# Order of the attention steps in a two-layer diffusion block (MLA and neighbourhood attention) on Trainium2

## Chip, core and metric

One NeuronCore of one Trainium2 chip. The metric is the device time of one execution in microseconds (us). TensorE (PE) multiplies and transposes into PSUM, ScalarE (ACT) and VectorE (DVE) read PSUM and SBUF, GpSimd (POOL) works on SBUF, SyncE (SP) issues the DMAs.

## What is computed

Two layers over 512 latent and 256 context tokens of width 1024. The mixer of layer 0 is multi-head latent attention with 12 heads (96 wide queries and keys, 64 wide values) beside a Fourier mix; the mixer of layer 1 is neighbourhood attention with 16 heads of 64 and a learned bias. Cut to the attention:

```python
def _mla_q(q_lat, g_cq, w_uq, g_q):            # layer 0
    q = (rms_norm(q_lat, g_cq) @ w_uq).reshape(B, N, A_HEADS, A_QK)
    return rms_norm(q, g_q)
def _mla_kv(kv_lat, k_rope, g_ckv, w_ukv, g_k):
    kv = (rms_norm(kv_lat, g_ckv) @ w_ukv).reshape(B, N, A_HEADS, A_NOPE + A_V)
    k_nope, v = kv[..., :A_NOPE], kv[..., A_NOPE:]
    k = rms_norm(jnp.concatenate([k_nope, k_r], axis=-1), g_k)
    return k, v
s = jnp.einsum('bqhd,bkhd->bhqk', qi, k).astype(jnp.float32) * scale
p = jax.nn.softmax(s, axis=-1).astype(v.dtype)
o = jnp.einsum('bhqk,bkhd->bqhd', p, v)
# layer 1: the same over a window of 8 x 16 neighbours plus the context keys, plus a bias
```

Behind each mixer stand an output projection and a SwiGLU (layer 0) or top-2-of-8 experts (layer 1).

## The kernel before

Every float32 product is taken as three: each operand is split into a high part of reduced precision (written by ACT as a Copy) and a low part (the difference, by DVE or POOL), and `mm3` (L399, its products at L402) issues high x high, high x low, low x high. The program is one instruction stream per engine, written out by hand, with semaphores between them; there is no scheduler, so the order on each engine is that of the code.

Attention goes by pairs of heads: 6 pairs in layer 0 (`pair0`), 8 in layer 1 (`pair1`), the first ones in a loop of two (`pairs`, L904). A pair has a front part (projection of keys, queries and values, norms, rotary part, split into high and low) and then J steps, one for a head and a block of 128 queries: J = 12 in layer 0 (per head four steps with 6 key tiles, two with 2 tiles for the context queries), J = 8 in layer 1 (4 or 5 tiles). A step j is, in this order: scores on TensorE into PSUM slot j % 4 (`scores`); maximum and its negative on DVE (layer 1: scale and bias first, into SBUF); exp with row sum on ACT into `p[j % 2]`; reciprocal of the sum on DVE (`rinv`); product on POOL; transposition on TensorE back into slot j % 4 (`turn`); its high part on ACT (`pt_hi`) and low part on DVE (`pt_lo`); the product with the values on TensorE into columns 768 to 896 of the slot (`values`); evacuation into `mix` on ACT (`out`, L801). `scores(j)` waits until `out(j - 4)` has freed the slot, through the semaphore `oev`.

PSUM has four slots of two banks. In layer 0 the front part has keys in slot 0, queries of head 0 in slot 1, of head 1 in slot 2, key norms and then values in slot 3. In layer 1 the key norm is in slot 0, keys in 1, queries in 2, values in 3, where they are turned again, since they are projected in the other orientation.

TensorE's loop (`att_pe`, L743) is in iteration j: scores(j), values(j - 3), turn(j - 1); in iteration J + 1 the next pair's head (its keys, in layer 0 also the queries of head 0) stands before values(j - 3). ACT's loop (`att_act`, L791) is: out(j - 3), exp(j), pt_hi(j - 1), and in iterations 3, 4, 5 (layer 0) or 1, 3, 5 (layer 1) the high part of one weight of the next pair (`pair_hi`, w_hi). DVE's (`att_dve`) is: maximum and negative of j, pt_lo(j - 2), rinv(j), and in layer 0 the low part of a weight. POOL's (`att_pool`) is the product for j, and in layer 1 half a low weight. What holds scores(j), L752:

```python
            pe.wait_ge(A["oev"], i * J + (j + 1))
```

Front part of layer 0 on DVE (`pair0`, L1708): queries of head 0, reciprocal `rk`, keys of head 0 (two operations, L1724 and L1727), keys of head 1, queries of head 1, both `k_lo`, `rq`, `v_lo`. POOL writes the rotary part of head 1's keys as soon as `rk` is there (L2032) and signals `kr`.

Of the kernel before, what the change touches and what calls it, by code (L numbers as in the profile page):

```python
# [136 lines left out]
def _build(nc, io, ctx):  # L137
# [604 lines left out]

    def att_pe(pe, l, i, before, nxt, head):  # L743

# [46 lines left out]
    def att_act(act, l, i, nxt, head):  # L791
        A = a_sem[l]
# [10 lines left out]

        for j in range(J + 3):
            if j == J + 2 and nxt:
                head(nxt[0])
            if j >= 3:
                out(j - 3)
            if j < J:
                h, b, tiles, nl, _ = steps[j]  # L810
                n = len(tiles) * P
                c = j % 8
                act.wait_ge(A["neg"], i * J + (j + 1))
                act.wait_ge(A["t"], i * J + (j + 1))
# [8 lines left out]
            if 1 <= j <= J:  # L823
                n = len(steps[j - 1][2]) * P
                act.wait_ge(A["t"], i * J + (j + 2))
                act.wait_ge(A["o"], i * J + j)
                act.activation(pt[(j - 1) % npt][0][:, 0:n], slot((j - 1) % 4, 0, n), ACT.Copy
                               ).then_inc(A["hi"], 1)
# [6 lines left out]
    def att_dve(dve, l, i, nxt):  # L835
        A = a_sem[l]
# [11 lines left out]
        for j in range(J + 2):  # L848
# [26 lines left out]
            if j >= 2:  # L875
                turned(j - 2)
            if j < J:
                dve.wait_ge(A["exp"], i * J + (j + 1))
                dve.reciprocal(rinv[:, c:c + 1], rsum[:, c:c + 1]).then_inc(A["inv"], 1)  # L879
            if l == 0 and 3 <= j <= 3 + 2 and nxt:  # L880
                pair_lo(dve, l, *nxt, ROLE_ORDER[j - 3])
# [58 lines left out]
    def _(pe):  # L940
# [120 lines left out]
        def queries0(i, h):  # L1061
            for a, b in pieces(T):
                for kc in range(2):
                    o = (h * 2 + kc) * P
                    ins = mm3(pe, slot(1 + h, a, b), [w[0][:, o:o + P] for w in (whi, wlo)],
                              [x[:, kc, a:b] for x in cq], kc == 0, kc == 1)
            return ins

        def head0(i):
# [5 lines left out]
            for a, b in pieces(T):  # L1075
                ins = mm3(pe, slot(0, a, b), [w[1][:, 0:P] for w in (whi, wlo)], [x[:, a:b] for x in ckv],
                          True, True)
# [4 lines left out]
        def pair0(i, nxt):  # L1082
# [112 lines left out]
        def pair1(i, nxt):  # L1195
# [9 lines left out]
            pe.wait_ge(lo_ready[2], i + (u[2] + LO0 + 1))  # L1205
            project(2, 3, T, range(KC)).then_inc(used[2], 1)
            pe.wait_ge(A["qsq"], i + 1)
            for b in range(4):
                ins = pe.matmul(slot(2, 1000 + b * 2, 1002 + b * 2), sqq1[:, b * P:(b + 1) * P], half2[:, :],
                                start=True, stop=True)  # L1210
            ins.then_inc(A["rq"], 1)

            def before(j):
                if j == 0:
                    pe.wait_ge(A["klo"], i + 1)
                    pe.wait_ge(A["qlo"], i + 1)
# [9 lines left out]

            att_pe(pe, 1, i, before, nxt, head1)

# [123 lines left out]
    def _(act):  # L1352
# [59 lines left out]
        def head0(i):  # L1412
            A, u = a_sem[0], AT["pr0"].u
            act.wait_ge(used[1], i + (u[1] + USED0 + 1))
            act.activation(sqk0[:, :], slot(0, 0, T), ACT.Square).then_inc(A["ksq"], 1)

        def pair0(i, nxt):
            A, u = a_sem[0], AT["pr0"].u
            act.wait_ge(A["qm"], i + 1)
            act.activation(sqq0[:, 0, :], slot(1, 0, T), ACT.Square).then_inc(A["qsq"], 1)  # L1420
            act.wait_ge(A["qx"], i * 2 + 1)
# [6 lines left out]
            act.wait_ge(used[2], i + (u[2] + USED0 + 1))  # L1428
            act.activation(rqs[:, 0:12], slot(3, 1000, 1012), ACT.Sqrt, bias=eps[:, 1:2]).then_inc(A["rqs"], 1)
            act.activation(v0[0][:, :, :], slot(3, 0, T), ACT.Copy).then_inc(A["vhi"], 1)  # L1430
            for h in range(2):
                act.wait_ge(A["kx"], i * 2 + (h + 1))
                if h == 0:
                    act.wait_ge(A["kd"], i + 1)
                act.activation(k0[0][:, h, :], kx0[h][:, :], ACT.Copy).then_inc(A["khi"], 1)
            act.wait_ge(A["qx"], i * 2 + 2)
# [63 lines left out]
        def pair1(i, nxt):  # L1500
# [117 lines left out]
    def _(dve):  # L1618
# [89 lines left out]
        def pair0(i, nxt):  # L1708
            A, u = a_sem[0], AT["pr0"].u

            def queries(h):
                dve.wait_ge(A["qsq"], i * 2 + (h + 1))
                dve.tensor_tensor(qx0[h][:, :], slot(1 + h, 0, T), csg[:, :], ALU.mult).then_inc(A["qx"], 1)

# [4 lines left out]
            dve.wait_ge(A["rk"], i + 1)  # L1719
            for h in range(2):  # L1720
                rows = slice(h * 64, h * 64 + 64)
                if h:
                    dve.wait_ge(A["kr"], i + 1)
                dve.scalar_tensor_tensor(out=kx0[h][0:64, :], in0=slot(0, 0, T)[rows, :], scalar=gcol[rows, 4:5],  # L1724
                                         in1=rk0[rows, :], op0=ALU.mult, op1=ALU.mult).then_inc(A["kx"], 1)
                if h == 0:
                    dve.tensor_tensor(kx0[0][64:128, :], krope[0:64, :], rk0[0:64, :], ALU.mult).then_inc(A["kd"], 1)  # L1727
            queries(1)
            for h in range(2):
# [5 lines left out]
            dve.wait_ge(A["vhi"], i + 1)  # L1735
            dve.tensor_tensor(v0[1][:, :, :], slot(3, 0, T), v0[0][:, :, :].bitcast(F32), ALU.subtract
                              ).then_inc(A["vlo"], 1)
            dve.wait_ge(A["rqd"], i + 1)
            att_dve(dve, 0, i, nxt)

# [90 lines left out]
        def pair1(i, nxt):  # L1831
# [12 lines left out]
            for h in range(2):  # L1844
# [4 lines left out]
            dve.reciprocal(rq[:, 0:8], rqs[:, 0:8]).then_inc(A["rqd"], 1)  # L1849
            dve.wait_ge(A["vhi"], i + 1)  # L1850
            dve.tensor_tensor(v1[1][:, :, :], slot(3, 0, T), v1[0][:, :, :].bitcast(F32), ALU.subtract
                              ).then_inc(A["vlo"], 1)
            dve.wait_ge(A["rqd"], i + 1)
            att_dve(dve, 1, i, nxt)

# [161 lines left out]
    def _(pool):  # L2017
# [3 lines left out]
        def pair0(i, nxt):  # L2021
# [234 lines left out]
```

## Time and profile before

| | |
|---|---|
| runs | 2555.55, 2558.95, 2564.67 us, median 2558.95 |
| profiled execution | 2559.43 us, its span 2557.6 us |
| TensorE busy (records) | 2344.2 us, 92% |
| weight loads | 1976.7 us, 77% |
| DVE, ACT, POOL busy | 1431.1, 1218.1, 284.9 us |
| granted TensorE clock, mean | 0.943 |

In the rows, PE is TensorE's products, the bracket at a row's end is the idle time of the engine ahead of it and what ended it, and PEclk is the granted clock as a share of 2.4 GHz. Attention of layer 0 lies from 205.5 to 597 us of the span, that of layer 1 from 1340 to 1823 us.

### The profile page before, as it was taken

To read this page: it belongs to the slowest core of one execution; us is meant where nothing else is said; L and a number is where in the kernel's file an instruction comes from. 1 tells how busy PE (TensorE), PEld (TensorE's weight loads), DVE (VectorE), ACT (ScalarE), POOL (GpSimd) and SP (SyncE) were. 2 spreads that over 40 slices of the span, in tenths; PEclk is the share of its full clock that TensorE was granted. 3 is DMA by queue.
4 is the path that set the end of the run, shared out by engine and by line. 5 is a ranking of instruction groups with operands and counts; after the bars stand their busy time and mean duration, and the time that the engine had idled before them with its cause. 6 is when DMAs were issued, how large, how long until landed. Compare 5 with 4: busy or idle time off the path is not lost. (4 is left out here: it accounts for less than half of the span.)

```text
span 2557.6 us, 32589 instructions
## 1 busy us (share of the span) xinstructions
PE 2344.2 (92%) x12520; PEld 1976.7 (77%) x12520; DVE 1431.1 (56%) x1973; ACT 1218.1 (48%) x1791; POOL 284.9 (11%) x225
## 2 busy tenths in 40 slices
PE   7987888889999999999998888888787999999997
PEld 2736777777699999989957778788676888888786
DVE  1245555554334443333344555545527999999897
ACT  2324445443243432323244444444336777777776
POOL 0002323331000000000002222222100000000000
PEclk9998888889999999999998988888888999999999
DMA  8052000003132432433241110012009999999997
GB/s 339 25 197 83 9 6 3 0 26 124 74 124 102 155 130 109 173 148 148 99 162 40 39 39 39 39 39 89 1 25 372 357 355 381 375 364 367 375 363 263
DMA packets 41431, 393.82 MB, mean 154 GB/s; under 512 B 5424, under 2 KB 5680, under 8 KB 11952
## 3 DMA queue, kind: packets, MB, share of 16 engines
q1 hardware_dynamic: 37696, 378.91, 38.2%
q0 software_dynamic: 3600, 13.11, 2.0%
q8 instruction: 85, 1.39, 0.2%
q14 instruction: 50, 0.41, 0.0%
HBM read 381.52 MB, written 11.53 MB: 154 GB/s over the span
## 5 line engine op out<-in xcount | busy, mean ns | idle before, releaser
L590 DVE TENSOR_TENSOR w_lo<-raw,w_hi 128x1024 fp32r<-128x1024 f32 (+1 forms) x181 | 211.0, 1171 | 364.1 <-ACT w_hi L585 364.1
L1964 DVE TENSOR_TENSOR w_lo<-raw,w_hi 128x1024 fp32r<-128x1024 f32 x302 | 362.2, 1222 | 27.7 <-ACT w_hi L1581 18.6
L585 ACT ACTIVATE w_hi<-raw 128x1024 fp32r<-128x1024 f32 (+2 forms) x202 | 200.5, 998 | 340.6 <-PE ps L402 325.0
L1581 ACT ACTIVATE w_hi<-raw 128x1024 fp32r<-128x1024 f32 x302 | 319.0, 1060 | 72.5 <-PE ps L402 54.3
L891 POOL TENSOR_TENSOR p<-p,rinv 128x768 f32<-128x768 f32 (+2 forms) x136 | 158.5, 1165 | 1256.9 <-DVE rinv L879 1256.9
L402 PE MATMUL ps<-xm_hi,w_hi 128*128 128x384 f32 x704 | 238.6, 339 | 0.3 <-issue 0.3
L402 PE MATMUL ps<-xm_hi,w_lo 128*128 128x384 f32 x704 | 235.4, 334 | 0.0
L402 PE MATMUL ps<-xm_lo,w_hi 128*128 128x384 f32 x704 | 235.3, 334 | 0.0
L402 PE MATMUL ps<-w_hi,xq_hi 128*128 128x512 f32 (+1 forms) x576 | 223.5, 388 | 1.4 <-DVE xq_lo L1956 1.4
L402 PE MATMUL ps<-w_hi,xq_lo 128*128 128x512 f32 (+1 forms) x576 | 215.8, 375 | 0.0
L402 PE MATMUL ps<-w_lo,xq_hi 128*128 128x512 f32 (+1 forms) x576 | 215.5, 374 | 0.0
L402 PE MATMUL ps<-pt_hi,v_hi 128*128 128x128 f32 x624 | 174.5, 280 | 8.2 <-DVE pt_lo L845 8.2
L402 PE MATMUL ps<-pt_lo,v_hi 128*128 128x128 f32 x624 | 178.1, 285 | 0.0
L402 PE MATMUL ps<-pt_hi,v_lo 128*128 128x128 f32 x624 | 177.5, 284 | 0.0
L769 PE MATMUL ps<-consts,p 128*128 128x128 f32 x624 | 112.2, 316 | 70.0 <-POOL p L891 68.5
L402 PE MATMUL ps<-xn_hi,w_hi 128*128 128x512 f32 (+1 forms) x416 | 148.8, 358 | 9.6 <-DVE w_lo L590 5.2
L801 ACT ACTIVATE mix<-ps 64x128 f32 (+1 forms) x136 | 36.9, 271 | 237.4 <-PE ps L402 237.3
L402 PE MATMUL ps<-xn_lo,w_hi 128*128 128x512 f32 (+1 forms) x416 | 145.0, 349 | 0.0
L402 PE MATMUL ps<-xn_hi,w_lo 128*128 128x512 f32 (+1 forms) x416 | 144.0, 346 | 0.0
L769 PEld LDWEIGHTS ps<-consts,p 128*128 128x128 f32 x624 | 77.9, 159 | 81.6 <-POOL p L891 81.6
L402 PEld LDWEIGHTS ps<-xm_hi,w_hi 128*128 128x128 f32 x704 | 132.2, 188 | 7.6 <-issue 6.5
L402 PEld LDWEIGHTS ps<-pt_hi,v_hi 128*128 128x128 f32 x624 | 126.5, 203 | 12.6 <-DVE pt_lo L845 12.3
(311 smaller groups left out, 5427.5 us busy)
## 6 DMA issues: line engine op xcount, KB each, us to landing
raw<-stream SPq DMA_DIRECT2D x168, 1536.0 KB, 8.5
raw_e<-stream SPq DMA_DIRECT2D x33, 1536.0 KB, 9.7
mod_e<-stream SPq DMA_DIRECT2D x15, 1536.0 KB, 10.2
mod_x<-stream SPq DMA_DIRECT2D x10, 1536.0 KB, 11.9
biasb<-bias SPq DMA_DIRECT2D x8, 896.0 KB, 4.5
res<-xT SPq DMA_DIRECT2D x1, 3072.0 KB, 10.6
raw<-fourier SPq DMA_DIRECT2D x2, 1536.0 KB, 13.4
raw<-stream SPq DMA_DIRECT2D x6, 512.0 KB, 3.6
```

Source lines behind the costliest of these rows:

```text
L402: ins = pe.matmul(out, w[a], x[b], start=first and n == 0, stop=last and n == 2, skip_group_check=skip)
L585: act.activation(whi[r][:, 0:cols], src, ACT.Copy).then_inc(hi_ready[r], 1)
L590: dve.tensor_tensor(wlo[r][:, 0:cols], src, whi[r][:, 0:cols].bitcast(F32), ALU.subtract).then_inc(lo_ready[r], 1)
L769: ins = pe.transpose(slot(j % 4, n * P, (n + 1) * P), p[j % 2][:, n * P:(n + 1) * P], ident[:, :])
L801: act.activation(mix[h * 64:(h + 1) * 64, ds(i, 1), b * P:(b + 1) * P], slot(j % 4, 768, 896)[h * 64:(h + 1) * 64, :], ACT.Copy).then_inc( ...
L891: pool.tensor_tensor(p[j % 2][:, 0:n], p[j % 2][:, 0:n], rinv[:, j % 8:j % 8 + 1].broadcast_to([P, n]), ALU.mult).then_inc(A["p"], 1)
L1581: act.activation(ring_hi[r][:, :], raw_e[s][:, u % 3, :], ACT.Copy).then_inc(ring_hi_ready[r], 1)
L1964: dve.tensor_tensor(ring_lo[r][:, :], raw_e[s][:, u % 3, :], ring_hi[r][:, :].bitcast(F32), ALU.subtract).then_inc(ring_lo_ready[r], 1)
```

## The change

Four parts. (1) In both layers TensorE's loop runs to J + 4: turn(j - 2) and values(j - 4), the first four scores in iterations 0 to 3, later ones at the end of their iteration; the next pair's head stands before the last values. ACT's loop is out(j - 4), pt_hi(j - 2), exp(j). (2) In layer 1 the scores of steps 0 and 1 stand inside the value projection (after six of its eight k), the sums for the query norm after two; the turning of the values comes after scores 2, their copy, high and low part stand inside the first two iterations of ACT and DVE. (3) In layer 0, k and the queries of head 0 swap slots 0 and 1. (4) In layer 0 the keys of head 0 are split before head 1's keys are computed, `k_lo` of head 1 and `v_lo` stand inside the first two iterations of DVE, and POOL's product waits for `kd` and not for `rk`. Its core:

```diff
-        for j in range(J + 3):
-            if j < J:
+        early = 4
+        if first:
+            first(scores)
+            early = 3
+        for j in range(J + 4):
+            if j < early and not (first and j < 2):
                 before(j)
                 scores(j)
-            if j == J + 1 and nxt:
+            if first and j == 2:
+                behind()
+            if j == J + 3 and nxt:
                 head(nxt[0])
-            if j >= 3:
-                values(j - 3)
-            if 1 <= j <= J:
-                turn(j - 1)
-
...
-        for j in range(J + 3):
-            if j == J + 2 and nxt:
+        for j in range(J + 4):
+            if j == J + 3 and nxt:
                 head(nxt[0])
-            if j >= 3:
-                out(j - 3)
+            if j >= 4:
+                out(j - 4)
+            if 2 <= j <= J + 1:
+                n = len(steps[j - 2][2]) * P
+                act.wait_ge(A["t"], i * J + (j + 1))
+                act.wait_ge(A["o"], i * J + (j - 1))
+                act.activation(pt[j % npt][0][:, 0:n], slot((j - 2) % 4, 0, n), ACT.Copy).then_inc(A["hi"], 1)
...
-                    ins = mm3(pe, slot(1 + h, a, b), [w[0][:, o:o + P] for w in (whi, wlo)],
+                    ins = mm3(pe, slot(2 * h, a, b), [w[0][:, o:o + P] for w in (whi, wlo)],
...
-            project(2, 3, T, range(KC)).then_inc(used[2], 1)
+            project(2, 3, T, range(2))
...
+            project(2, 3, T, range(2, 6))
+
+            def first(scores):
+                pe.wait_ge(A["klo"], i + 1)
+                pe.wait_ge(A["qlo"], i + 1)
+                scores(0)
+                scores(1)
+                project(2, 3, T, range(6, KC)).then_inc(used[2], 1)
+
+            def behind():
+                pe.wait_ge(A["vc"], i + 1)
+                for tb in range(6):
+                    ins = pe.transpose(slot(3, tb * P, (tb + 1) * P), sq1[:, tb * P:(tb + 1) * P], ident[:, :])
+                ins.then_inc(A["vt"], 1)
...
+            keys(0)
+            dve.tensor_tensor(kx0[0][64:128, :], krope[0:64, :], rk0[0:64, :], ALU.mult).then_inc(A["kd"], 1)
+            keys_lo(0)
+            dve.wait_ge(A["kr"], i + 1)
+            keys(1)
+            queries(1)
...
+            def idle(j):
+                if j == 0:
+                    dve.wait_ge(A["vhi"], i + 1)
+                    dve.tensor_tensor(v0[1][:, :, :], slot(3, 0, T), v0[0][:, :, :].bitcast(F32), ALU.subtract
+                                      ).then_inc(A["vlo"], 1)
+                if j == 1:
+                    keys_lo(1)
...
-            pool.wait_ge(A["rk"], i + 1)
-
+            pool.wait_ge(A["kd"], i + 1)
```

The first place is ACT in a pair of layer 1, about iterations 2 to 5: `p` is an exp, `pt_hi` the high part of a transposition, `mix` an evacuation, `w_hi` the next pair's weight. Before:

```order
L801 ISA [waits a1_o]
L801 ACTIVATE mix_116<-ps 64x128
L821 ACTIVATE p_1_124,rsum<-p_1_124,nneg 128x512 [waits a1_t,a1_neg]
L825 REGISTER_ALU
L827 ACTIVATE pt_0_hi<-ps 128x640 [waits a1_o,a1_t]
L585 ACTIVATE w_hi_58<-raw_55 128x1024 [waits used0,raw_full0]
L801 ISA [waits a1_o]
L801 ACTIVATE mix_116<-ps 64x128
L821 ACTIVATE p_0_123,rsum<-p_0_123,nneg 128x512 [waits a1_t,a1_neg]
L825 REGISTER_ALU
L827 ACTIVATE pt_1_hi<-ps 128x512 [waits a1_o,a1_t]
```

After:

```order
L835 ACTIVATE p_0_123,rsum<-p_0_123,nneg 128x640 [waits a1_t,a1_neg]
L820 REGISTER_ALU
L822 ACTIVATE pt_1_hi<-ps 128x640 [waits a1_o,a1_t]
L835 ACTIVATE p_1_124,rsum<-p_1_124,nneg 128x512 [waits a1_t,a1_neg]
L585 ACTIVATE w_hi_58<-raw_55 128x1024 [waits used0,raw_full0]
L810 ISA [waits a1_o]
L810 ACTIVATE mix_116<-ps 64x128
L820 REGISTER_ALU
L822 ACTIVATE pt_0_hi<-ps 128x640 [waits a1_o,a1_t]
L835 ACTIVATE p_0_123,rsum<-p_0_123,nneg 128x512 [waits a1_t,a1_neg]
L810 ISA [waits a1_o]
L810 ACTIVATE mix_116<-ps 64x128
```

The evacuation for a step stood ahead of an exp and now stands behind it, and behind the weight where there is one.

The second place is DVE in a pair of layer 0, from the keys to the first maximum: `kx` are the keys of a head, `qx` the queries of head 1. Before:

```order
L1724 SCALAR_TENSOR_TENSOR kx_0_111<-ps,consts,rk_110 64x768 [waits a0_rk]
L1727 TENSOR_TENSOR kx_0_111<-krope,rk_110 64x768
L1724 SCALAR_TENSOR_TENSOR kx_1_115<-ps,consts,rk_110 64x768 [waits a0_kr]
L1712 REGISTER_ALU
L1713 TENSOR_TENSOR qx_1_109<-ps,csg 128x768 [waits a0_qsq]
L1731 TENSOR_TENSOR k_lo<-kx_0_111,k_hi 128x768 [waits a0_khi]
L1731 TENSOR_TENSOR k_lo<-kx_1_115,k_hi 128x768 [waits a0_khi]
L1734 RECIPROCAL rq<-rqs 128x12 [waits a0_rqs]
L1736 TENSOR_TENSOR v_lo<-ps,v_hi 128x768 [waits a0_vhi]
L853 REGISTER_ALU [waits a0_rqd]
L856 TENSOR_REDUCE nmax<-ps 128x1 [waits a0_s]
L858 TENSOR_SCALAR nneg<-nmax,rq 128x1 [waits a0_max]
```

After:

```order
L1744 SCALAR_TENSOR_TENSOR kx_0_111<-ps,consts,rk_110 64x768 [waits a0_rk]
L1753 TENSOR_TENSOR kx_0_111<-krope,rk_110 64x768
L1749 TENSOR_TENSOR k_lo<-kx_0_111,k_hi 128x768 [waits a0_khi]
L1744 SCALAR_TENSOR_TENSOR kx_1_115<-ps,consts,rk_110 64x768 [waits a0_kr]
L1734 REGISTER_ALU
L1735 TENSOR_TENSOR qx_1_109<-ps,csg 128x768 [waits a0_qsq]
L1759 RECIPROCAL rq<-rqs 128x12 [waits a0_rqs]
L861 REGISTER_ALU [waits a0_rqd]
L864 TENSOR_REDUCE nmax<-ps 128x1 [waits a0_s]
L866 TENSOR_SCALAR nneg<-nmax,rq 128x1 [waits a0_max]
L1765 TENSOR_TENSOR v_lo<-ps,v_hi 128x768 [waits a0_vhi]
L888 RECIPROCAL rinv<-rsum 128x1 [waits a0_exp]
```

The first `k_lo` moved ahead of head 1's keys, the second one and `v_lo` behind a maximum.

## Rows read from the trace of the kernel before

**Rows 1.** Busy time of each engine in both attention stages, layer 0 and layer 1.
```profile
core 0: us, PE busy (x) PEld busy (x) DVE busy (x) ACT busy (x) POOL busy (x), PEclk, DMA share, GB/s
205.50:597.00 391.50, 327.91 (x2171) 294.58 (x2171) 221.77 (x365) 195.11 (x375) 121.34 (x90) 0.87 0.04 13
1340.00:1823.00 483.00, 428.05 (x2603) 385.51 (x2601) 252.16 (x448) 197.82 (x364) 125.22 (x106) 0.89 0.11 44
```

**Rows 2.** Timeline, second pair of layer 0, keys to first transposition: start, length, engine, line, operation.
```profile
286.09 1.80 POOL L2032 TENSOR_TENSOR kx<-krope,rk 128x768 f32<-128x768 f32 x1 [5.36 <-DVE rk L1718]
...
287.09 1.62 DVE L1727 TENSOR_TENSOR kx<-krope,rk 64x768 f32<-64x768 f32 x1
...
290.67 1.82 DVE L1731 TENSOR_TENSOR k_lo<-kx,k_hi 128x768 fp32r<-128x768 f32 x2
...
291.65 1.28 ACT L817 ACT_TABLE_LOAD   x1
...
291.81 0.79 PE L402 MATMUL ps<-k_hi,q_hi 128*128 128x512 f32 x1 [4.40 <-issue]
...
295.37 0.99 ACT L817 ACTIVATE p<-ps,nneg,rq 128x768 f32<-128x768 f32 x1 [2.44 <-DVE nneg L858]
...
298.25 1.54 PE L769 MATMUL ps<-consts,p 128*128 128x128 f32 x6 [2.23 <-POOL p L891]
```

**Rows 3.** Timeline, the same pair: first values, then two steps of six tiles.
```profile
303.79 0.33 PE L402 MATMUL ps<-pt_hi,v_hi 128*128 128x128 f32 x1 [0.46 <-DVE pt_lo L845]
...
317.19 0.50 PE L402 MATMUL ps<-k_hi,q_hi 128*128 128x512 f32 x1 [0.21 <-ACT mix L801]
...
318.54 0.96 DVE L856 TENSOR_REDUCE nmax<-ps 128x1 f32<-128x768 f32 x1 [0.24 <-PE ps L402]
...
319.79 0.99 ACT L817 ACTIVATE p<-ps,nneg,rq 128x768 f32<-128x768 f32 x1 [0.26 <-DVE nneg L858]
...
320.53 0.47 PE L402 MATMUL ps<-k_hi,q_hi 128*128 128x512 f32 x1
```

**Rows 4.** Timeline, end of that pair: last evacuation and TensorE's next work.
```profile
341.07 0.27 ACT L801 ACTIVATE mix<-ps 64x128 f32 x1
...
341.47 1.12 PE L1088 MATMUL ps<-sqk,consts 128*128 128x512 f32 x2 [0.99 <-ACT mix L801]
```

**Rows 5.** Timeline, third pair of layer 1, first maximum to last transposition.
```profile
1483.46 0.47 DVE L865 SCALAR_TENSOR_TENSOR p<-ps,rq,biasb 128x256 f32<-128x256 f32 x1
...
1485.27 0.72 ACT L821 ACTIVATE p<-p,nneg 128x512 f32<-128x512 f32 x1 [1.41 <-DVE nneg L873]
...
1487.45 1.12 PE L769 MATMUL ps<-consts,p 128*128 128x128 f32 x4 [4.85 <-POOL p L891]
...
1493.19 0.31 PE L402 MATMUL ps<-pt_hi,v_hi 128*128 128x128 f32 x1
...
1496.58 0.56 PE L402 MATMUL ps<-k_hi,q_hi 128*128 128x256 f32 x1
...
1500.95 0.44 PE L402 MATMUL ps<-k_hi,q_hi 128*128 128x384 f32 x1
...
1502.13 0.62 DVE L865 SCALAR_TENSOR_TENSOR p<-ps,rq,biasb 128x384 f32<-128x384 f32 x1 [0.33 <-PE ps L402]
...
1504.17 0.44 PE L402 MATMUL ps<-k_hi,q_hi 128*128 128x384 f32 x1
...
1504.22 0.83 ACT L821 ACTIVATE p<-p,nneg 128x640 f32<-128x640 f32 x1
...
1505.53 1.04 ACT L585 ACTIVATE w_hi<-raw 128x1024 fp32r<-128x1024 f32 x1
...
1512.97 0.62 PE L769 MATMUL ps<-consts,p 128*128 128x128 f32 x4
```

**Rows 6.** Busy time and clock: layer 0 until the clock fell; layer 1 behind the pause.
```profile
370.20:379.90 9.70, 8.98 (x76) 8.40 (x75) 6.49 (x13) 4.82 (x12) 3.02 (x3) 1.00 0.00 0
1487.50:1499.00 11.50, 10.89 (x50) 10.60 (x50) 6.98 (x17) 6.49 (x12) 5.51 (x5) 0.50 0.00 0
```

More of the change, by code:

```diff
@@ L741, in operands, with att_pe @@
         return (q0, k0, v0, p0, pt0, mix0) if l == 0 else (q1, k1, v1, p1, pt1, mix1)
-    def att_pe(pe, l, i, before, nxt, head):
+    def att_pe(pe, l, i, before, nxt, head, first=None, behind=None):
         A = a_sem[l]
@@ L778, in values, with att_act @@
             ins.then_inc(A["o"], 1)
-        for j in range(J + 3):
-            if j < J:
+        early = 4
[4 more added lines that the diff above has]
+            if j < early and not (first and j < 2):
                 before(j)
                 scores(j)
-            if j == J + 1 and nxt:
+            if first and j == 2:
+                behind()
+            if j == J + 3 and nxt:
                 head(nxt[0])
-            if j >= 3:
-                values(j - 3)
-            if 1 <= j <= J:
-                turn(j - 1)
-    def att_act(act, l, i, nxt, head):
+            if j >= 4:
+                values(j - 4)
+            if 2 <= j <= J + 1:
+                turn(j - 2)
+            if early <= j < J:
+                before(j)
+                scores(j)
+    def att_act(act, l, i, nxt, head, values_hi=lambda j: None):
         A = a_sem[l]
@@ L822, in att_act @@
                                    accum_out=rsum[:, c:c + 1]).then_inc(A["exp"], 1)
[L823 to L828, printed above, removed]
+            values_hi(j)
             if l == 0 and 3 <= j <= 3 + 2 and nxt:
@@ L833, in att_act, with att_dve @@
                 pair_hi(act, l, *nxt, ROLE_ORDER[j // 2])
-    def att_dve(dve, l, i, nxt):
+    def att_dve(dve, l, i, nxt, values_lo=lambda j: None, idle=lambda j: None):
         A = a_sem[l]
@@ L876, in att_dve @@
                 turned(j - 2)
+            idle(j)
             if j < J:
@@ L1075, in head0 @@
             for a, b in pieces(T):
-                ins = mm3(pe, slot(0, a, b), [w[1][:, 0:P] for w in (whi, wlo)], [x[:, a:b] for x in ckv],
+                ins = mm3(pe, slot(1, a, b), [w[1][:, 0:P] for w in (whi, wlo)], [x[:, a:b] for x in ckv],
                           True, True)
@@ L1225, in before @@
                     pe.wait_ge(A["vlo"], i + 1)
-            att_pe(pe, 1, i, before, nxt, head1)
+            att_pe(pe, 1, i, before, nxt, head1, first, behind)
         head1(0)
@@ L1414, in head0 @@
             act.wait_ge(used[1], i + (u[1] + USED0 + 1))
-            act.activation(sqk0[:, :], slot(0, 0, T), ACT.Square).then_inc(A["ksq"], 1)
+            act.activation(sqk0[:, :], slot(1, 0, T), ACT.Square).then_inc(A["ksq"], 1)
         def pair0(i, nxt):
@@ L1419, in pair0 @@
             act.wait_ge(A["qm"], i + 1)
-            act.activation(sqq0[:, 0, :], slot(1, 0, T), ACT.Square).then_inc(A["qsq"], 1)
+            act.activation(sqq0[:, 0, :], slot(0, 0, T), ACT.Square).then_inc(A["qsq"], 1)
             act.wait_ge(A["qx"], i * 2 + 1)
@@ L1429, in pair0 @@
             act.activation(rqs[:, 0:12], slot(3, 1000, 1012), ACT.Sqrt, bias=eps[:, 1:2]).then_inc(A["rqs"], 1)
+            act.wait_ge(A["kx"], i * 2 + 1)
+            act.wait_ge(A["kd"], i + 1)
+            act.activation(k0[0][:, 0, :], kx0[0][:, :], ACT.Copy).then_inc(A["khi"], 1)
             act.activation(v0[0][:, :, :], slot(3, 0, T), ACT.Copy).then_inc(A["vhi"], 1)
[L1431 to L1435, printed above, removed]
+            act.wait_ge(A["kx"], i * 2 + 2)
+            act.activation(k0[0][:, 1, :], kx0[1][:, :], ACT.Copy).then_inc(A["khi"], 1)
             act.wait_ge(A["qx"], i * 2 + 2)
@@ L1712, in queries @@
                 dve.wait_ge(A["qsq"], i * 2 + (h + 1))
[L1713 removed]
+                dve.tensor_tensor(qx0[h][:, :], slot(2 * h, 0, T), csg[:, :], ALU.mult).then_inc(A["qx"], 1)
             dve.wait_ge(A["o"], i * 12 + NPT[0])
@@ L1719, in pair0, with keys, keys_lo @@
             dve.wait_ge(A["rk"], i + 1)
-            for h in range(2):
+            def keys(h):
                 rows = slice(h * 64, h * 64 + 64)
-                if h:
-                    dve.wait_ge(A["kr"], i + 1)
-                dve.scalar_tensor_tensor(out=kx0[h][0:64, :], in0=slot(0, 0, T)[rows, :], scalar=gcol[rows, 4:5],
+                dve.scalar_tensor_tensor(out=kx0[h][0:64, :], in0=slot(1, 0, T)[rows, :], scalar=gcol[rows, 4:5],
                                          in1=rk0[rows, :], op0=ALU.mult, op1=ALU.mult).then_inc(A["kx"], 1)
[L1726 to L1729, printed above, removed]
+            def keys_lo(h):
                 dve.wait_ge(A["khi"], i * 2 + (h + 1))
```

42 lines of the change are left out of this document (20 added, 22 removed).

## Prediction

> **What bounds the kernel now.** I read four views. First the two attention stages as wholes [rows 1]: together they are 874.5 us of the span of 2557.6, TensorE has records in 756.0 of them, and the change touches nothing outside. So there are 118.5 us of TensorE idle time, plus what the lower clock costs (granted 0.87 and 0.89). Then one pair of layer 0, from its keys to its first transposition [rows 2]: TensorE stands still for 4.40 us ahead of the first scores and for 2.23 us ahead of the first transposition, each time at the end of a chain DVE, ACT, POOL. Then the steps after it [rows 3], where it waits 0.2 to 0.5 us, and the pair's end [rows 4]: 0.99. In layer 1 [rows 5] one pause dominates, 4.85 us ahead of the first transposition. Last the clock [rows 6]: the 4.85 us pause drops TensorE to its lower level (1.2 GHz, shown as 0.50) for 11.5 us.
>
> I write S, T, V for a step's scores, transposition and values on TensorE, E for its exp, O for its evacuation (L801), H for the high half of the turned p (L827).
>
> **What does not change.** From V0 on, TensorE's own order is the same in both kernels: V(j-4), T(j-2), S(j). New is that S2 stands ahead of T0 and S3 ahead of T1 (in layer 0), that S0 and S1 of layer 1 stand inside the value projection, and that the next pair's head comes after V(J-2) instead of ahead of it. No instruction and no table load is added. The larger change is on ACT: an iteration was O(j-3), E(j), H(j-1) and is O(j-4), H(j-2), E(j). E(j) no longer waits for V(j-3). But S(j+1) needs its PSUM slot from O(j-3), which now stands behind E(j) and behind the w_hi of that iteration.
>
> **Layer 0, first scores.** Now POOL's kx (286.09, 1.80 us) and DVE's kx half (287.09) overlap, and DVE's takes 1.62 against 0.91 for one of the two k_lo of twice the rows [rows 2]. It ends at 0.82 us past POOL's end, so I take the two as excluding each other. With POOL's behind `kd`, DVE's ends at 287.95, ACT's k_hi runs 288.0 to 288.84, POOL 288.0 to 289.8, and k_lo of head 0 waits for POOL: 289.8 to 290.7. S0 starts at 290.85 instead of 291.81, **-0.96**. If k_lo does not wait, it is 0.9 earlier still; if it loses another POOL length, 1.8 later: bounds -1.9 and +0.8. S1 and S2 follow to 296.85 at the lower clock (2.1 each, as S0 and S1 took). The second chain is ACT's: keys 1 to 291.65, queries 1 to 292.6, q_hi to 293.5, table load 1.28, E0 at 294.78 instead of 295.37. On to rinv (+1.12), POOL (+0.24, 1.47): T0 at 297.65 instead of 298.25, **-0.6**. DVE's v_lo (0.90) now stands between nneg and rinv of step 0, and E0 (1.1 us) covers it; k_lo of head 1 waits for POOL's p until 297.6 and delays rinv 1 by 0.1. T1 comes at 300.3 to 300.85 with S3 before it, H0 and pt_lo end at 300.7, V0 starts at 301.5 instead of 303.79 [rows 3], **-2.3**.
>
> **Layer 0, the steps.** One loop will tie S(j) to S(j+1): nmax and nneg 1.25 from the end of S(j) to E (318.54 to 319.79), E 0.99 to ACT's next, O 0.27 (also in [rows 4]), and about 0.1 of hand-over: 2.6, with S itself 1.3, **3.9** for a step of six tiles [rows 3]. Now S7 to S8 takes 3.34 (317.19 to 320.53). A step of two tiles takes about 3.0 in the loop and is bound by TensorE's own work. Carried through the twelve steps: V0 -2.3, S7 at 314.1 instead of 317.19 (-3.1: in steps 4 to 6 E no longer waits for V), S8 at 318.0 instead of 320.53 (-2.5, a new wait of 1.5 for O4), T of step 11 -1.4.
>
> **Layer 0, the end.** V10 (0.62) ahead of the head hides the head's wait of 0.3, and ACT's square of the keys runs before the last O instead of between the last two, so TensorE's 0.99 becomes 0.5 [rows 4]. The last O comes at 338.4 instead of 341.07, 2.65 us earlier. Everything to the next pair's reciprocal hangs on it. **Layer 0: 5 x -2.65 - 1.4 = -14.7.**
>
> **Layer 1, start.** S0 stands after six of the eight k of the value projection, at 1478.0 in the pair of [rows 5]; the low parts it needs are there by then. S0 ends at 1478.95, and as now E0 follows 1.8 us after DVE's first operation (1483.46, 1485.27): 1480.8, and p0 ready at 1482.9. TensorE does the last two k, S2 and the values' transpositions, T0 at 1483.55 instead of 1487.45, **-3.9**. T1 waits for p1 (rinv 1484.7, POOL 0.25 + 1.25): 1486.3, a pause of 2.1. v_lo stands ahead of step 2 on DVE until 1486.4, pt_lo of step 0 ends at 1489.0, V0 at 1489.1 instead of 1493.19, **-4.1**, after a pause of 1.2.
>
> **Layer 1, the steps.** The same loop: scale, add, maximum and nneg 2.09 (1502.13 to E at 1504.22), E 0.83, O 0.27, hand-over 0.1 and S 0.98: **4.3 us for five tiles, 3.9 for four**, against 3.22 now (1500.95 to 1504.17) [rows 5]. In iterations 3 and 5 the w_hi (1.04) stands in it too: S4 waits 1.7 us for O0, S6 waits 2.3 for O2. S4 at 1493.3 (before 1496.58), S5 1497.2 (1500.95), S6 1502.6 (1504.17), T7 1512.2 (1512.97). With V6 ahead of the head the pair comes out **-0.93**. All this with the upper clock. The last pair has no w_hi: -2.9. **Layer 1: 7 x -0.93 - 2.9 = -9.4.**
>
> **The clock.** One pause of 4.85 becomes pauses of 2.1, 1.2, 1.7, 0.9, 2.3 and 1.5 with short work between. The row that speaks for a loss: the clock fell at 379.9 after a stretch in which TensorE was busy for 9.0 of 9.7 us [rows 6]; so it falls more easily here. And from 1487.5 it stayed low for 11.5 us with TensorE busy in 10.9 of them. A step then took 4.37 (1496.58 to 1500.95) instead of 3.22. In a loop with pauses only S's share (0.7) lands in full, the rest in part: low from T1 to S5, it costs 0.7 for S4, 0.7 for S5 and 0.6 of V1, **+2.0** a pair, 8 x 2.0 = +16. The least price is 0 (the pauses swallow it), the largest is the second rival's. In layer 0 the two pauses of 1.5 ahead of S8 and S9 may do the same; at the same 2.0, in three of six pairs, **+6**.
>
> **Sum.** -14.7 - 9.4 + 16 + 6 = -2.1 on the profiled execution's 2559.4 (its span and 1.8 around it), which lies 0.5 above the median of the runs. **I forecast 2557**, no change; own range 2549 to 2568. 0.3%, 7.7 us, is about what a measurement of this kernel tells from no change.
>
> **Rivals.** (1) **The clock holds.** In layer 1 the level is low now only behind the pause of 4.85 us, and the longest pause left there is 2.3. Then the sum is -14.7 - 9.4 = -24: **2535**; with a part of the pairs dropping, up to 2551. It needs the clock low in fewer than seven of the eleven stretches charged above. Against it: 379.9 [rows 6]. Chance 0.34. (The Trainium skill, "TensorE: Matmul & The Clock Gate", HAM oscillation, ties the loss of the clock to long idle gaps of TensorE between short pieces of work. By that rule this rival is the likely one, at 2535; the fall at 379.9, after no such gap, is the row that does not agree.) (2) **Slower: O behind E in layer 1.** The loop of 4.3 us, with w_hi 5.3, leaves TensorE 1 to 2 us idle in each of the last four steps; if it takes nearly unbroken work to bring the level back (10.9 of 11.5 us did it late [rows 6]), it stays low until the next head. With every step from S4 to V6 at the low price the head starts 6.6 us later than now: 7 x 6.6 = +46, with layer 0 at -14.7 + 6 = -8.7, **2597**. If it is low only from S7 on, +2.9 a pair, 7 x 2.9 = +20: **2571**. It decides from +1.1 a pair on, and passes 0.3% at +2.3. Against it: now the level comes back in every pair, and by S5 at the latest. Chance 0.28. (3) **DVE's k_lo does not wait for POOL** in layer 0. S0 is then 0.9 and T0 0.75 earlier, 6 x 0.75 = 4.5 off the sum: **2553**. Against it: the 1.62 us at 287.09 [rows 2]. Chance 0.04.
>
> **Numbers.** Forecast 0.34, first rival 0.34, second 0.28, third 0.04; the forecast and the third, which differ by one term, hold 0.38 and are the likeliest. Of that, 0.03 lies past each bound of 7.7 us. Faster by over 0.3%: 0.34 + 0.03 = 0.37; within: 0.32; slower: 0.28 + 0.03 = 0.31. Cases of both signs hold most of it, so the range for 8 in 10 leaves out only the ends of the two rivals: 2534 (below it the clock would have to gain something) to 2585 (above it the clock is low in most steps of layer 1).
>
> **What would show it.** In the profile after: the first scores in layer 0 about 1 us earlier relative to the reciprocal's end, k_lo right after POOL's kx, T0 0.6 earlier; in layer 1 S0 and S1 inside the value projection, no pause above 2.5, and S waiting for ACT's mix where before hardly any did (well over 1 us at S4 and S6). A pair of layer 0 should take about 62.5 instead of 65.2, one of layer 1 60.6 with the clock at 1.00, 62 to 64 otherwise. Wrong it is if S4 and S6 of layer 1 wait for something else, if the mean granted clock of layer 1 rises above 0.95, or if it falls below 0.85.

## The result, and the profile after

The changed kernel takes **2578.07 us** (median of six runs, 2570.41 to 2588.09) beside 2560.09 for the kernel before (six runs, 2555.55 to 2564.67): ratio **1.0061, interval 1.004 to 1.0083**. It is slower, where no change (2557, by itself 2549 to 2568) had been forecast; it lies inside the wide range (2534 to 2585) and in the second rival's field (2571 to 2597). The profiled execution took 2578.4 us, 19.0 more than the one before.

Where the 19 us are, by the start of the first operation behind each stage (the split of `mix` into high and low). Layer 0 ends at 583.5 instead of 599.7, **-16.2**. Layer 1, from the first key norm to that split, takes 1330.2 to 1841.2 = 511.0 us instead of 1343.3 to 1823.8 = 480.5, **+30.5**. The stages between and behind, which the change does not touch, took 3.1 and 1.5 us more; what made these 4.6 I did not find, but over all the traces of this case these two stages take from 743.6 to 748.3 us and from 733.3 to 740.5.

First the page of the kernel after, the slices of its span: TensorE and its clock.

```profile
PE   7987888889999999999998899999787999999997
...
PEclk9998999999999999999998878868888999999999
```

A slice is 64.4 us, so slices 21 to 29 hold layer 1's attention. There the granted clock goes down to 0.6. The same stages as in [rows 1], in exact windows: layer 0 to its end, and layer 1.

```profile
205.00:583.50 378.50, 313.01 (x2185) 280.87 (x2186) 221.16 (x366) 199.53 (x382) 118.81 (x90) 0.92 0.04 14
1330.20:1841.20 511.00, 463.31 (x2587) 420.64 (x2585) 252.26 (x448) 195.89 (x365) 125.20 (x106) 0.82 0.11 41
```

To compare pairs, the windows from the first key norm of pair 1 to the last one of pair 8, seven pairs of layer 1 with the same 2315 TensorE records, of before:

```profile
205.00:599.70 394.70, 329.84 (x2185) 296.23 (x2186) 222.19 (x366) 196.69 (x381) 121.34 (x90) 0.87 0.04 13
1343.30:1773.70 430.40, 381.79 (x2315) 342.87 (x2314) 220.76 (x392) 176.77 (x323) 116.05 (x98) 0.89 0.12 48
```

and of after:

```profile
1330.20:1792.40 462.20, 422.38 (x2315) 383.24 (x2314) 220.79 (x392) 176.00 (x323) 116.03 (x98) 0.81 0.12 45
```

This is the reading that decides the case. The seven pairs became 31.8 us longer, and yet TensorE is idle for **less** of them: 430.4 - 381.8 = 48.6 us before, 462.2 - 422.4 = 39.8 after. Its busy time grew by 40.6 us with the same work. The clock says why: a mean of 0.89 over 430.4 us means 2 x 0.11 x 430.4 = 95 us at the lower level, 0.81 over 462.2 means 176 us; of the 81 more, half, 40, is lost as work that takes twice as long. The steps were reordered as meant, and the pauses became shorter in sum; the time at the lower level nearly doubled. ("Level" is TensorE's granted clock, 1.00 or 0.50 in the rows.)

Layer 0 shows the reverse. Idle time is unchanged (394.7 - 329.8 = 64.9, 378.5 - 313.0 = 65.5), busy time is 16.8 us shorter, and the clock rose from 0.87 to 0.92.

What TensorE waited for in layer 1, after (in us, times, longest):

```profile
PE ps L769 <- POOL p L901: 18.6, 8, 2.4
PE ps L402 <- ACT mix L810: 18.1, 25, 2.1
PE ps L402 <- DVE pt_lo L853: 10.2, 12, 1.2
```

and before:

```profile
PE ps L769 <- POOL p L891: 46.8, 26, 4.9
PE ps L402 <- DVE pt_lo L845: 3.8, 8, 0.8
PE ps L402 <- ACT mix L801: 3.2, 7, 0.5
```

One long wait a pair (4.85 us for POOL's p [rows 5]) is now 2.35, and 15 us of waits for the evacuation came in its place. The timeline of TensorE in the third pair of layer 1, after, with its pauses in brackets (T0, T1, V0, S4, S6):

```profile
1475.77 0.60 PE L769 MATMUL ps<-consts,p 128*128 128x128 f32 x4
...
1478.72 0.97 PE L769 MATMUL ps<-consts,p 128*128 128x128 f32 x5 [2.35 <-POOL p L901]
...
1481.43 0.48 PE L402 MATMUL ps<-pt_hi,v_hi 128*128 128x128 f32 x1 [0.46 <-DVE pt_lo L853]
...
1485.73 0.58 PE L402 MATMUL ps<-k_hi,q_hi 128*128 128x256 f32 x1 [0.38 <-ACT mix L810]
...
1497.13 0.69 PE L402 MATMUL ps<-k_hi,q_hi 128*128 128x384 f32 x1 [2.11 <-ACT mix L810]
```

ACT ahead of that S6 (1497.13): exp, the weight's high part, and only then the evacuation that frees the slot.

```profile
1495.05 0.83 ACT L835 ACTIVATE p<-p,nneg 128x640 f32<-128x640 f32 x1 [3.08 <-PE ps L769]
...
1495.88 1.04 ACT L585 ACTIVATE w_hi<-raw 128x1024 fp32r<-128x1024 f32 x1
1496.83 0.25 ACT L810 ACTIVATE mix<-ps 64x128 f32 x1
```

And the level in the three stretches of this pair:

```profile
1478.70:1492.40 13.70, 12.84 (x58) 12.15 (x59) 8.00 (x19) 6.26 (x14) 6.84 (x6) 0.52 0.00 0
1492.40:1496.90 4.50, 2.62 (x22) 2.38 (x21) 2.74 (x6) 1.85 (x4) 0.85 (x2) 0.88 0.00 0
1496.90:1517.00 20.10, 19.87 (x88) 19.39 (x89) 6.87 (x14) 5.38 (x14) 6.59 (x6) 0.51 0.32 124
```

The level falls with T1's pause, comes back between 1492.4 and 1493, and falls again within S6's pause of 2.11 us. Then it stays low for 20 us in which TensorE has records in 19.87 of 20.10, through the rest of the pair and into the next one's head. Before, the same pair fell once, behind the 4.85 us [rows 6].

Layer 0, second pair, for the details that the prediction named (all 2.8 us earlier, by the pair ahead):

```profile
285.32 1.81 POOL L2066 TENSOR_TENSOR kx<-krope,rk 128x768 f32<-128x768 f32 x1 [7.40 <-DVE kx L1753]
...
286.21 1.73 DVE L1749 TENSOR_TENSOR k_lo<-kx,k_hi 128x768 fp32r<-128x768 f32 x1 [0.97 <-ACT k_hi L1449]
...
288.07 0.79 PE L402 MATMUL ps<-k_hi,q_hi 128*128 128x512 f32 x1 [4.88 <-DVE k_lo L1749]
...
295.05 0.55 PE L769 MATMUL ps<-consts,p 128*128 128x128 f32 x3 [2.12 <-POOL p L901]
...
314.85 0.50 PE L402 MATMUL ps<-k_hi,q_hi 128*128 128x512 f32 x1 [1.27 <-ACT mix L810]
```

k_lo, 0.91 us without POOL beside it [rows 2], takes 1.73 and ends at 287.94, 0.8 after POOL's operation (287.13): as if it had begun only when that one ended. The first k_lo of all six pairs takes 1.73 here.

### The profile page after: what moved, and what is told of

The parts are those of the page before. It is cut to its first block and busy times, and to the rows that moved or that the text cites. A ratio compares the mean times of both kernels' runs of the same rounds, so it can differ in the third digit from the quotient of the medians.

```text
span 2576.5 us, 32591 instructions
## 1 busy us (share of the span) xinstructions
PE 2369.0 (92%) x12520; PEld 2000.7 (78%) x12520; DVE 1430.8 (56%) x1973; ACT 1219.8 (47%) x1791; POOL 281.8 (11%) x225
## 5 line engine op out<-in xcount | busy, mean ns | idle before, releaser
L1999 DVE TENSOR_TENSOR w_lo<-raw,w_hi 128x1024 fp32r<-128x1024 f32 x302 | 362.5, 1223 | 27.0 <-ACT w_hi L1603 16.8
L402 PE MATMUL ps<-pt_hi,v_hi 128*128 128x128 f32 x624 | 187.9, 301 | 10.7 <-DVE pt_lo L853 10.5
L402 PE MATMUL ps<-pt_lo,v_hi 128*128 128x128 f32 x624 | 192.1, 308 | 0.0
L402 PE MATMUL ps<-pt_hi,v_lo 128*128 128x128 f32 x624 | 191.9, 307 | 0.0
L402 PE MATMUL ps<-k_hi,q_hi 128*128 128x512 f32 (+2 forms) x248 | 102.3, 413 | 61.2 <-ACT mix L810 33.6
L402 PEld LDWEIGHTS ps<-pt_hi,v_hi 128*128 128x128 f32 x624 | 140.6, 225 | 14.2 <-DVE pt_lo L853 14.2
L402 PEld LDWEIGHTS ps<-pt_lo,v_hi 128*128 128x128 f32 x624 | 140.5, 225 | 0.0
L402 PEld LDWEIGHTS ps<-pt_hi,v_lo 128*128 128x128 f32 x624 | 140.4, 225 | 0.0
```

The source lines that it names most:

```text
L402: ins = pe.matmul(out, w[a], x[b], start=first and n == 0, stop=last and n == 2, skip_group_check=skip)
L1999: dve.tensor_tensor(ring_lo[r][:, :], raw_e[s][:, u % 3, :], ring_hi[r][:, :].bitcast(F32), ALU.subtract).then_inc(ring_lo_ready[r], 1)
```

## The experiments

Theory (A): layer 1 loses by TensorE's level, and what makes it fall so often is the evacuation behind exp and w_hi. Rivals: (B) the early scores or TensorE's new order cost something by themselves; (C) the waits for the evacuation cost as waits, and the low level is only their sign.

**Each layer alone.** One kernel keeps the change in layer 0 and has layer 1's front part, ACT's and TensorE's loop as before; the other the reverse.

```diff
 def att_pe(...):                       # the same in att_act
+        if l == 1:                     # second kernel: l == 0
+            for j in range(J + 3):     # loop of the kernel before
+                ...
+            return
```

> Layer 1 as before in all its parts, layer 0 as changed. If the two layers add up, as the traces say (layer 0 ended 16.2 us earlier, layer 1 took 33.6 longer), this gives 2560 - 16 = 2544 us, range 2540 to 2549. If layer 0's gain is bought with something later (a clock that starts layer 1 or the MLP otherwise), it is above 2552.

Measured 2547.44 beside 2556.45, ratio 0.9964 (0.995 to 0.9978): -9.0, inside the range. Its trace has layer 0 end at 583.4, as in the changed kernel, but only a part of these 16 us arrives: the stage between takes 745.1 us (743.6 before), layer 1 480.8 (480.5), what stands behind it 736.6 (733.8). Why is open.

> Layer 0 as before, layer 1 as changed. If the layers add up: 2560 + 34 = 2594 us, range 2586 to 2602. If the loss needs both, it is below 2580.

Measured 2585.88 (2573.67 to 2593.03), ratio 1.0108 (1.0079 to 1.0138): +29.4. The median lies just below the lower end that I had given (2586). The sum, +20.4, agrees with the +18.0 of the changed kernel: layer 0's part gains, layer 1's loses, and they add. In its trace layer 1 takes 500.6 us, with the same instructions as the 511.0 of the changed kernel; the clock there is 0.85 instead of 0.82. So one trace of this layer 1 can lie some 10 us from another.

**ACT's order alone.** Everything of the change stays, except that ACT's loop is O(j-3), E(j), H(j-1) as before; in layer 1, in layer 0, and in both.

```diff
-        for j in range(J + 4):
-            ...
-            if j >= 4:
-                out(j - 4)
-            ...                        # pt_hi(j - 2), then exp(j)
+        for j in range(J + 3):
+            ...
+            if j >= 3:
+                out(j - 3)
+            ...                        # exp(j), then pt_hi(j - 1)
```

> The changed kernel, only ACT's loop of layer 1 in its old order: out(j - 3), exp(j), pt_hi(j - 1). Theory (evacuation behind exp and w_hi holds the scores four steps later): the waits of the scores for mix go, the early start of the first steps (about 4 us a pair) stays, and the level comes back sooner: 2515 to 2535 us. Rival (the early scores themselves cost: the pauses of 2.3 us ahead of the second transposition drop the clock): layer 1 stays slow, 2565 us or more.

Measured 2522.88 beside 2556.45, ratio 0.9868 (0.9854 to 0.9882). Layer 1 falls from 511.0 to 457.2 us. Rival B falls: with all of the early scores and TensorE's new order, and with T1's pause of 2.4 us still there, this is 34 us faster than the kernel before. Its seven pairs, and its waits in layer 1:

```profile
1329.90:1739.20 409.30, 374.12 (x2314) 336.16 (x2313) 220.71 (x392) 176.15 (x323) 116.03 (x98) 0.92 0.13 51
```

```profile
PE ps L769 <- POOL p L934: 21.7, 18, 2.4
PE ps L402 <- DVE pt_lo L886: 12.5, 15, 1.2
PE ps L402 <- ACT mix L810: 3.2, 7, 0.5
```

The waits for `mix` are back at 3.2; the clock is 0.92 and TensorE's busy time 48 us shorter than in the changed kernel, and its idle time only 4.6 us (35.2 for 39.8).

> The changed kernel, only ACT's loop of layer 0 in its old order. Theory: in layer 0 the late evacuation cost 1.5 us in two steps and gave some back in steps 4 to 6, so this lies within 6 us of the changed kernel's 2578. Rival (layer 0's gain of 16 us comes from exp that no longer waits for the values): 2590 us or more.

Measured 2568.34, ratio 1.0046 (1.0032 to 1.006). By medians 10 us better than the changed kernel, outside what I had expected; by ratios 4, with intervals that overlap. The trace has layer 0 end at 575.9 instead of 583.5, and its layer 1, the same as in the changed kernel, takes 504.5 us instead of 511.0. So in layer 0 too the new order of ACT costs some 5 to 9 us (all six traces with the old order there end it between 574.8 and 578.4, the six with the changed one between 583.2 and 583.9), and the gain there comes from the rest of the change; between the front part and TensorE's order no run tells.

> The changed kernel with ACT's loop of both layers in its old order; all else as changed. If the two gains found so far add (layer 1's order took 55 us off the changed kernel, layer 0's 10), this gives 2513 us, range 2508 to 2518, and is the fastest of all. If they do not add, it stays at 2523.

Measured 2521.86, ratio 0.9856 (0.9838 to 0.9874), 9 us short of the sum of the two. Layer 0 ends at 578.4, 4.8 us earlier than with layer 1's order alone (583.2), and layer 1 takes 457.6. So by the traces layer 0's order gave some 5 us here, and of the 10 that I had added 6.5 stand in the trace in layer 1, which that edit does not touch. What is left of the 9 us stays open.

**The weight's high part.** In the changed kernel, w_hi of layer 1 moves from behind exp in iterations 1, 3, 5 to ahead of exp in 2, 4, 6. The evacuation still stands behind exp.

```diff
+            if l == 1 and j in (2, 4, 6) and nxt:
+                pair_hi(act, l, *nxt, ROLE_ORDER[j // 2 - 1])
             if j < J:
                 ...                    # exp(j)
-            if l == 1 and j in (1, 3, 5) and nxt:
-                pair_hi(act, l, *nxt, ROLE_ORDER[j // 2])
```

> The changed kernel, only the three w_hi of a layer 1 pair moved from behind exp(1), exp(3), exp(5) to behind pt_hi(0), pt_hi(2), pt_hi(4), so that they no longer stand between exp and the next out. Theory by the sum: two waits of scores for mix get 1 us shorter in seven pairs, 14 us, and with less pause the level comes back sooner: 2550 to 2566 us. Rival (exp itself ahead of out is what holds the scores): 2570 us or more.

Measured 2544.22, ratio 0.9946 (0.9927 to 0.9965): 34 us back by the medians, 29 by the ratios, more than expected, from the place of three operations of 1.04 us a pair. In the trace layer 1 takes 477.4 us. Its waits are what speaks against rival C:

```profile
PE ps L402 <- ACT mix L810: 21.2, 25, 1.4
PE ps L769 <- POOL p L901: 18.6, 8, 2.4
```

TensorE waits **longer** for `mix` than in the changed kernel (21.2 for 18.1), but never more than 1.4 us at once instead of 2.1. The seven pairs have 0.90 instead of 0.81, 383.2 us busy instead of 422.4, and idle time of 45.6 instead of 39.8. More waiting, 33 us less time.

**Two parts that were small or unproved.** With ACT's loops as before in both layers, POOL's keys in layer 0 wait for the reciprocal as before (`kd` to `rk`); and, in another kernel, layer 1's front part is as before (no early scores).

```diff
-            pool.wait_ge(A["kd"], i + 1)
+            pool.wait_ge(A["rk"], i + 1)
```

```diff
-            project(2, 3, T, range(2))
+            project(2, 3, T, range(KC)).then_inc(used[2], 1)
...
-            def first(scores):
-                ...
-                scores(0)
-                scores(1)
-                project(2, 3, T, range(6, KC)).then_inc(used[2], 1)
```

> As e5, but POOL's product of the keys waits for rk again instead of kd. My step said that DVE and POOL exclude each other there; then DVE's second half of the keys is 0.8 us later but k_lo no longer waits 0.9 for POOL, and the two nearly cancel: within 3 us of e5. If kd is what makes the early first scores: 4 to 6 us above e5.

Measured 2520.55, ratio 0.9853 (0.9837 to 0.987) beside 2521.86: whether POOL starts before or after DVE's second half of the keys does not show in the time, which fits with the two excluding each other either way.

> As e5, but the front part of layer 1 as before: scores 0 and 1, the turning and the splitting of the values all behind the whole value projection. Theory (the early start is worth about 4 us in each of 8 pairs, and the 4.85 us pause comes back): 2540 to 2552 us. Rival (most of e3's gain is the clock, not the early start): within 12 us of e5.

Measured 2545.82, ratio 0.996 (0.9947 to 0.9974). The early scores are worth 24 us. Without them layer 1 takes 481.1 us, as before (480.5): TensorE's new order alone gives nothing there.

**The level by itself.** In the changed kernel no wait is taken away and none is shortened; TensorE gets products that nobody reads (96 columns of the identity into PSUM columns that are free) ahead of the waits of layer 1.

```diff
+        FILL = {("t", 1): 14, ("v", 0): 8, ("s", 4): 11, ("s", 5): 6, ("s", 6): 15, ("s", 7): 10}
+        def fill(what, j):
+            for _ in range(FILL.get((what, j), 0) if l == 1 else 0):
+                a = 0 if what == "s" else 896
+                pe.matmul(slot(j % 4 if what == "s" else 0, a, a + 96), ident[:, :], ident[:, 0:96], start=True, stop=True)
...
+            fill("s", j)               # ahead of scores(j); "t" ahead of turn(j), "v" of values(j)
             pe.wait_ge(A["oev"], i * J + (j + 1))
```

> The changed kernel, with matmuls that nobody reads put into TensorE's pauses of layer 1 (each 96 columns of the identity into columns of PSUM that are free): 14 ahead of T1's wait, 8 ahead of V0's, 11, 6, 15 and 10 ahead of the waits of S4, S5, S6 and S7. They add no wait and shorten none. Theory (the changed kernel loses by the clock: short pauses followed by long work at the lower level, seven pairs of layer 1 at 0.81 with 40 us more of TensorE time): the level stays up through most of layer 1, its granted clock is above 0.93, and the 40 us come back in good part: 2545 to 2560 beside 2578, although the pauses' chain (E, O, S) is as it was. Rival (the waits for O cost by themselves, and the level is only their sign; or the added work costs more than it brings): 2578 or more, with a granted clock as now or with the idle time moved elsewhere.

Measured 2569.91, ratio 1.0036 (1.002 to 1.0052): not the 2545 to 2560 of the theory. The level did hold, at 1.00 in all but 3.4 us of layer 1, and yet layer 1 took 501.4 us. The trace told why: a filler took 0.23 us (14 of them 3.26 us), the 64 of a pair 14.7 us, more than the pauses of the changed kernel (39.8 / 7 = 5.7), and the waits for p were gone altogether: the fillers had become the bound. So the run did not tell A from C, and I sized them anew:

```diff
-        FILL = {("t", 1): 14, ("v", 0): 8, ("s", 4): 11, ("s", 5): 6, ("s", 6): 15, ("s", 7): 10}
+        FILL = {("t", 1): 9, ("v", 0): 5, ("s", 4): 6, ("s", 5): 3, ("s", 6): 9, ("s", 7): 5}
```

> As the kernel with fillers on the changed one, with fewer: 9 ahead of T1's wait, 5 ahead of V0's, 6, 3, 9 and 5 ahead of those of S4 to S7. There each of the 64 a pair took 0.23 us, 14.7 us a pair, about twice the pauses of this kernel at the upper level (T1 2.1, V0 1.2, S4 1.7, S5 0.9, S6 2.3, S7 and on 1.5), so they stood in TensorE's way: layer 1 was at 1.00 in all but 3 us, and yet took 501.9 us instead of 511.0. Now they take 37 x 0.23 = 8.5 us, no more than the pauses of the chain E, O, S. Theory (what layer 1 lost is the level, and the steps themselves are as the sum without the clock said, 480.5 - 9.4 = 471): the level still holds and layer 1 takes 470 to 482 us, in all 2540 to 2552. Rival (the steps cost more than the sum said, whatever the level): the level holds, and layer 1 takes 490 us or more, 2557 or more in all. If the level falls again in most pairs, the run says nothing between the two.

Measured **2544.82**, ratio 0.9953 (0.9939 to 0.9966). Its seven pairs:

```profile
1330.60:1758.00 427.40, 406.36 (x2834) 368.62 (x2832) 220.82 (x392) 173.89 (x323) 116.21 (x98) 1.00 0.13 49
```

Layer 1 takes 476.2 us instead of 511.0. The instructions of the change are all there, in their order; some 60 us of useless work were added (7 x 8.5), and the time fell by 33 us (by the ratios 28). TensorE still waits 20.6 us there behind its fillers, never more than 0.8 at once, so they hardly stand in its way. Rival C falls, and the price of the level is measured: **34.8 us in layer 1** of the profiled execution. The same layer 1 took 500.6 and 504.5 us in the kernels with layer 1's change alone and with ACT's old order in layer 0; against these the price is 24.4 and 28.3. The three lengths go with the time at the lower level, 150, 164 and 184 us.

**The same on the best kernel** (that with POOL's keys behind `rk`), with fillers at the two pauses left, T1 and V0: first 16 and 8, then 10 and 5.

```diff
+        FILL = {("t", 1): 16, ("v", 0): 8}       # then {("t", 1): 10, ("v", 0): 5}
```

> The kernel with both of ACT's loops in the order of before (2520.6 measured), with matmuls that nobody reads ahead of T1's wait (16) and V0's (8) in layer 1, the two pauses that are left there. Theory: the stretches at the lower level in layer 1 (some 65 to 89 us in all, half of them given back if it stays up) go for the most part: 2490 to 2510, granted clock of the seven pairs above 0.96. Rival (the level falls for something other than these two pauses, or the fillers delay T1 and V0): 2520 or more.

Measured 2506.14, ratio 0.9789 (0.9764 to 0.9814).

> As the kernel with fillers on the best one, with 10 ahead of T1's wait instead of 16, and 5 ahead of V0's instead of 8: in that run T1 came 0.1 us behind its last filler and V0 without a pause, so some of them stood in the way. Theory: the level still holds in nearly all of layer 1, and up to 9 x 0.23 = 2 us a pair come back, less what the pauses need: 2494 to 2504 beside 2506.1. Rival (the two pauses are only just short enough with the larger fillers): the level falls in several pairs again, 2508 to 2520.

Measured **2499.2**, ratio **0.9772** (0.9758 to 0.9787), the fastest of all: 58.6 us below the kernel before; it computes all that the reference does. One stretch of about 10 us at the lower level is left in its layer 1. Its seven pairs:

```profile
1323.10:1714.40 391.30, 376.88 (x2525) 337.98 (x2524) 220.66 (x392) 176.18 (x323) 116.30 (x98) 0.99 0.14 53
```

## Why the prediction was wrong

- **Layer 0, first scores and transposition: right; the total in part by luck.** S0 came at 288.07 (288.05 with the 2.8 us by which the pair is earlier), T0 at 295.05 (294.85), V0 at 298.11 (298.7); k_lo's 1.73 us fit with its waiting for POOL, as I took it, so the third rival falls. The second pair takes 62.4 us (62.5 had been said, 65.2 before). The sum was -14.7, the trace has -16.2. But the sum had no gain of the level in it, and the trace shows all of the gain as shorter work (busy -16.8, idle time +0.6). How much of it the level gave is open: with layer 0's change alone the level was low for 68 us of layer 0 instead of 58, and layer 0 was as short. And by the run of that kernel only 9.0 of the 16 us reach the whole time.
- **Layer 0, the clock: wrong, +6 that did not come.** S8 and S9 wait 1.27 and 1.28 us for O (1.5 had been said), but the level stayed at 1.00 through them. What I had not put in the sum is that the level comes out better here: its low stretch in the second pair went from about 285 to 300 before to 284 to 291 after, and the time at the low level in layer 0 from 102 to 58 us.
- **Layer 1, the start: right.** T1's pause was 2.35 (2.1), S0 and S1 stand inside the value projection. T0 at 1475.77 and V0 at 1481.43 are where they had been said to be (1483.55 and 1489.1, less the 7.8 us by which this pair is earlier). The early scores' gain is what the experiment without them shows, 24 us.
- **Layer 1, the steps: the mechanism right, the gain too large.** S6 waits 2.11 us for O2 behind exp and w_hi (2.3 had been said); S4 waits only 0.38 for O0 where 1.7 had been said, as the work ahead of it ran at the lower level. With the level at 1.00 throughout, in the kernel with the smaller fillers, a pair takes 427.4 / 7 = 61.1 us (60.6 had been said). But against before that is 476.2 - 480.5 = -4.3 in layer 1, where the sum had -9.4; no run isolates the other 5 us.
- **Layer 1, the clock: the step that failed.** The term was +2.0 a pair, +16 in all. It charged one low stretch, from T1 to S5, and in the third pair that one came as said: about 1479 to 1492.4. It charged nothing behind S6's pause, and that pause dropped the level again, for 20.1 us. Measured against the kernel with the level held, the level costs 34.8 / 8 = **4.4 a pair**, or 3.1 and 3.5 by the two other traces of the same layer 1. The one stretch was itself priced somewhat low: with ACT's old order only T1's and V0's pauses are left, and fillers there take layer 1 from 457.6 to 435.0 us, 2.8 a pair. (These are means: from pair to pair the time at the lower level goes from some 7 to some 41 us.) With the measured terms the changes are -16.2 - 4.3 + 34.8 = +14.3, with the 4.6 outside the stages 18.9. One of the signs of being wrong that the prediction names came too: the mean granted clock of layer 1 is 0.82, below 0.85, and a pair takes 462.2 / 7 = 66.0 us where 62 to 64 had been said.
- **The second rival was the case**, between its two ends (2571 and 2597), though not in its first form: the level did come back between the two pauses. Its +2.9 and +6.6 are the change of a whole pair against before, and the measured one is 31.8 / 7 = +4.5.
- **The first rival's ground** (the longest pause left is 2.3 us, so the clock holds) fell: the level dropped with pauses of 2.35 and 2.11 us. I had tied that rival to a rule of the Trainium skill, "TensorE: Matmul & The Clock Gate", HAM oscillation, on long gaps; the trace does not agree with the reading that only such gaps do it. The same page of the Trainium skill, in "A second HAM failure mode: psum-queue depth-cycling", says that short stops between groups of products, where a kernel goes round its PSUM banks, make the clock go up and down as well. That is this kernel's loop of scores, evacuation and slot, and for the second of the two falls the trace agrees: the level falls between 1496.0 and 1496.5, within a pause of 2.11 us for `mix`. T1's pause is one for p.

## What to carry to other kernels

When steps are reordered, book TensorE's busy time, its idle time and its granted clock apart: here the pauses shrank in sum and the kernel still lost, since each pause of about 2 us can be followed by 14 to 20 us of work at half the clock. On the engine that both makes p and empties the slots, put what frees a slot ahead of exp, and nothing long (a weight's 1.04 us) between the two; that order alone took 54 us out of layer 1 (511.0 to 457.2), much of it by the level (184 us low, then 75). And test the clock by products that nobody reads ahead of a wait, sized below the pause: they tell a lost level from a lost microsecond, and are a means as well (2520.6 to 2499.2).

## What had not been expected

- The time does not follow the waits: 39.8 us of waits for `mix` and p (21.2 + 18.6) with a longest `mix` wait of 1.4 us took 33 us less than 36.7 us of them (18.1 + 18.6) with a longest of 2.1.
- In layer 0, pauses of 1.27 and 1.28 us for the evacuation left the level at 1.00; in layer 1 the 2.11 us of S6 did not. With one kernel for each I don't say where between the two the line is, or that it is one of length alone.
- Once low, the level can stay low under work without a break: 19.87 us of records in 20.10 us, at 0.51.
- A microsecond at the lower level cost less than the half that it takes from the work: 184 us low in layer 1 cost 34.8, and 150 and 164 us cost 24.4 and 28.3, 0.16 to 0.19 each. The pauses take up the rest: without the fillers' 59.5 us (an estimate, 7 x 8.5), TensorE's work in the seven pairs with the level held is 406.4 - 59.5 = 346.9 us instead of 422.4, but fillers and idle time together are 80.5 instead of the 39.8 of idle time.
- A filler of 96 columns took 0.23 us, and too many of them cost 25 us of the 33 that they bring.
